# Six weight units ahead of the expert stage's first gather, four behind it, in a one-core encoder layer

## Chip, cores and metric

The kernel runs on one core of one Trainium2 chip. The metric is the device time of one execution in microseconds (us): the median over repeated executions without a profiler. Lower is better.

## What is computed

One post-norm encoder layer in float32 over 512 tokens of width 1024: a mixer of three branches, then a mixture of experts. Only the second half matters here:

```python
def route(h2, router_w, router_b):
    scores = jax.nn.sigmoid(h2 @ router_w)
    ...                       # one of 8 groups per token, the 2 best experts inside it
    return expert, w / jnp.sum(w, axis=-1, keepdims=True)

def expert_block(args):       # for each expert, its tokens' rows
    xblk, e = args
    act = jax.nn.silu(xblk @ w1[e]) * (xblk @ w3[e])
    return act @ w2[e]
...
h = layer_norm(alpha * h + mix, ln_mix_g[l], ln_mix_b[l])
ffn = moe_ffn(h, router_w, router_b, moe_w1[l], moe_w3[l], moe_w2[l])
h = layer_norm(alpha * h + ffn, ln_ffn_g[l], ln_ffn_b[l])
```

There are 32 experts; w1 and w3 are 1024 x 512 each and w2 is 512 x 1024, so an expert has 6 MB of weights and all of them 192 MB.

## The kernel before

The program is a row of blocks (front, mLSTM, DeltaNet, back). The function `back` holds the end of the mixer, the routing and the expert stage. Five engines each run an instruction stream of their own, in the order of the code, and meet at semaphores: TensorE (PE), VectorE (DVE), ScalarE (ACT), GpSimd (POOL), and SyncE (SP), which issues most transfers.

**Weights.** `weight_units` cuts the weights into 192 units of 1 MB (half of w1, w3 or w2 of one expert). Its order is w1, w1, w3, w3 of expert 0; then w1, w1, w3, w3 of expert 1 and w2, w2 of expert 0; then the same for experts 2 and 1, and so on. Unit q lands in room q % 12 of the tile `wraw`. So units 0 and 1 are w1 of expert 0, 2 and 3 its w3, 4 to 7 are w1 and w3 of expert 1, 8 and 9 are w2 of expert 0, and 10 and 11 are w1 of expert 2. `first_weights` (L1739 to L1742) issues units by number; rooms 6 to 11 hold the mixer's data before, which is why they are filled late. From unit 12 on `sync_program` (L1744 to L1759) issues a unit once its room's last reader is done.

**Expert stage.** The h2 rows (LN output, the experts' input) are stored to a DRAM tensor `h2_dram`, 128 tokens at a time: three tiles by SP (L1997), the last by ACT (L2137, semaphore `last_out`), after DVE has written it (L2208). The trace calls that tensor `h_dram`, as it does the other of its kind. DVE writes each expert's list of row numbers, `rows_all` (L2309, semaphore `rows_done`). POOL waits for the three stores, for `last_out` and for `rows_done` (L2405 to L2407), and then gathers the rows of experts 0 and 1 with indirect transfers (L1763, semaphores `gathered[0]` and `gathered[1]`), and of expert e+2 when PE has taken expert e. PE turns the gathered rows (L1792); ACT and DVE split them into a high and a low part (`xs`, L1873 and L1929) and do the same with each w1 and w3 unit (`whi` L1868 by ACT, `wlo` L1925 by DVE, three buffers each); PE multiplies both parts (L1808, L1809); then h1 and h3 are turned and summed (L1816, L1823, L1935, L1939), act = silu(h1) * h3 is made (L1943), and PE multiplies by w2 straight from `wraw` (L1836). w2 of expert e-1 runs inside expert e's turn. POOL scatters the result to `y_dram` (L1769).

After experts 0 and 2 (`between`, L2356) DVE also works out what happens to experts with more than 64 tokens (`spare_rows`, L2313 on, and `spare_experts`, L2337 on), in its own stream ahead of the next product.

Of the kernel before, what the change touches and what calls it, by code (L numbers as in the profile page):

```python
# [1572 lines left out]
def weight_units(count):  # L1573

    units = []
    for e in range(count + 1):
        if e < count:
            units += [("w1", e, 0), ("w1", e, 1), ("w3", e, 0), ("w3", e, 1)]
        if e >= 1:
            units += [("w2", e - 1, 0), ("w2", e - 1, 1)]  # L1580
    return units
# [11 lines left out]
def back(nc, sem, sb, pb, cn, v):  # L1593
# [10 lines left out]
    with st:  # L1604
# [102 lines left out]
        S = Signals()  # L1707
# [19 lines left out]
        def wait(eng, count, value):  # L1727

            if value > 0:
                eng.wait_ge(count.sem, count.base + value)  # L1730
# [8 lines left out]
        def first_weights(sp, places):  # L1739
            for q in places:  # L1740
                which, e, half = weight_units(NE)[q]
                sp.dma_start(raw[:, q, :], dram[which][e][:, half * HALF:(half + 1) * HALF]).then_inc(S.w_in[q].sem, 16)  # L1742

        def sync_program(sp, S, count, expert, begun, between=None):  # L1744
            units = weight_units(count)
            for q, (which, e, half) in enumerate(units):
                if q < begun:
                    continue
                if q >= NRAW:
                    before, eb, hb_ = units[q - NRAW]  # L1750
                    if before == "w2":
                        wait(sp, S.w2_used, 2 * eb + hb_ + 1)
                    else:
                        wait(sp, S.lo_done, split_unit(eb, before, hb_) + 1)
                sp.dma_start(raw[:, q % NRAW, :], expert(sp, dram[which], e)[:, half * HALF:(half + 1) * HALF])\
                    .then_inc(S.w_in[q % NRAW].sem, 16)
                if between is not None:
                    between(q)
# [22 lines left out]
        def all_scattered(eng, S, count):  # L1781
            for i in range(2):
                wait(eng, S.scattered[i], 16 * ((count + 1 - i) // 2))
# [179 lines left out]
        def blocks_left(eng):  # L1963
            eng.wait_ge(over_ready, 1)
            return eng.value_load(flag[0:1, 0:1], min_val=0, max_val=OVER)
# [5 lines left out]
        with nc.Block() as block:  # L1971
            @block.sync
            def _(sp):
                for row, col in ((v["ln_mix_g"], gcol), (v["ln_mix_b"], bcol)):
                    sp.dma_start(col, row.rearrange("o (p k) -> (o p) k", k=KT)).then_inc(col_in, 16)
                for c in range(KT):
                    sp.dma_start(sig[:, c, :], v["kept_dram"][0, c]).then_inc(kept_in[c // 2], 16)
                    sp.dma_start(merged[:, c, :], v["kept_dram"][1, c]).then_inc(kept_in[c // 2], 16)
                    if c not in (1, 5):
                        continue  # L1980
                    half = c // 4
                    sp.dma_start(wo[:, half, :, :], w_out.rearrange("(k p) n -> p k n", p=P)[:, :, half * 512:half * 512 + 512]).then_inc(wo_in[half], 16)
                sp.dma_start(lng, v["ln_mix_g"].to_broadcast([P, DM])).then_inc(ln_in, 16)
                sp.dma_start(lnb, v["ln_mix_b"].to_broadcast([P, DM])).then_inc(ln_in, 16)
                first_weights(sp, range(2))
                sp.wait_ge(branch_done, KT)
                for t in range(NT):
                    sp.dma_start(h2[:, t, :], v["h_dram"][t * P:(t + 1) * P, :]).then_inc(h_in[t], 16)
                for t in range(NT):
                    if t == NT - 1:  # L1990
                        sp.wait_ge(out_done, 2 * NT - 1)
                        first_weights(sp, (2, 3, 8, 9))
                        sp.wait_ge(out_done, 2 * NT)
                        first_weights(sp, (4, 5, 6, 7, 10, 11))
                    else:
                        sp.wait_ge(h2_ready, t + 1)
                        sp.dma_start(v["h2_dram"][t * P:(t + 1) * P, :], h2[:, t, :]).then_inc(h2_out, 16)  # L1997

                def between(q):
                    if q == 6 * 8:  # L2000
                        sp.wait_ge(over_ready, 1)
                        sp.dma_start(gf, v["ln_ffn_g"].to_broadcast([P, DM])).then_inc(lnf_in, 16)
                        sp.dma_start(bf, v["ln_ffn_b"].to_broadcast([P, DM])).then_inc(lnf_in, 16)

                sync_program(sp, S, NE, lambda eng, w, e: w[e], NRAW, between)
                left = blocks_left(sp)
                with sp.If(left > 0):
                    all_scattered(sp, S, NE)
                    sync_program(sp, S2, OVER, further, 0)
                    all_scattered(sp, S2, OVER)  # L2010
                all_scattered(sp, S, NE)
                for t in range(NT):
                    sp.dma_start(yr[:, t, :, :], v["y_dram"].rearrange("(s q) d -> s q d", q=2)[t * P:(t + 1) * P, :, :]).then_inc(y_in[t], 16)
                for t in range(NT):
                    sp.wait_ge(o_ready, t + 1)
                    sp.dma_start(v["out"][t * P:(t + 1) * P, :], yr[:, t, 0, :]).then_inc(out_stored, 16)
                sp.wait_ge(out_stored, 16 * NT)
# [435 lines left out]
```

## Time and profile before

| | |
|---|---|
| median of 3 executions | 1339.78 us (1339.38 to 1341.02) |
| the profiled execution, its own time | 1348.41 us |
| span of its instructions | 1346.6 us |
| mean granted TensorE clock | 0.952 |
| PE busy (share of span) | 1218.8 us (91%) |
| DVE, ACT, POOL busy | 813.4, 608.3, 172.8 us |
| HBM read, written | 269.13 MB, 18.89 MB |

The span is from the first to the last instruction of the profiled execution. PE's busy time is of pipelined matmuls, so a busy PE need not be a fast one. All times in rows below are microseconds from the start of the span.

### The profile page before, as it was taken

Reading aid. Unit: us, or ns where it says so; the run is one execution under the profiler, and the core shown is the slowest. Engines: PE = TensorE matmul, PEld = TensorE weight load, DVE = VectorE, ACT = ScalarE, POOL = GpSimd, SP = SyncE. Lnnn points to the kernel's source line nnn. Section 1 sums busy time; section 2 is a strip of 40 time slices with the busy share of each in tenths; the row PEclk is TensorE's granted clock in tenths of the full one; section 3 lists DMA queues with packets and bytes.
Section 4 is the critical chain, followed back from the end, with each engine's and each line's share of the span. In section 5 each row is a group of like instructions: output and inputs, shape, how many; then the busy total and the mean of one; then the engine's idle time right before and its main releaser. Section 6 shows DMA issues by size and latency. Waiting matters only on the chain.

```text
span 1346.6 us, 14600 instructions
## 1 busy us (share of the span) xinstructions
PE 1218.8 (91%) x5514; PEld 853.4 (63%) x5514; DVE 813.4 (60%) x1021; ACT 608.3 (45%) x777; POOL 172.8 (13%) x180
## 2 busy tenths in 40 slices
PE   4999998989999999898898399999999999999990
PEld 3788866766778687776377355566665555655540
DVE  7787842774444445336654486666666666666636
ACT  6354435544314223123222265566666666666632
POOL 1000250022223123120000001111111111111000
PEclk8999988989999999898899599999999999999995
DMA  6323321121212212211744789999999999999904
GB/s 239 95 76 112 126 63 40 45 81 55 79 40 63 79 37 59 63 40 51 272 177 172 293 304 361 358 399 404 398 403 399 399 395 392 401 399 395 377 7 191
DMA packets 97180, 280.67 MB, mean 208 GB/s; under 512 B 8904, under 2 KB 58696, under 8 KB 71888
## 3 DMA queue, kind: packets, MB, share of 16 engines
q1 hardware_dynamic: 91840, 270.74, 54.1%
q0 software_dynamic: 5120, 8.40, 1.9%
q8 instruction: 46, 0.75, 0.2%
q10 hardware_dynamic: 144, 0.52, 0.1%
q14 instruction: 30, 0.25, 0.0%
HBM read 269.13 MB, written 18.89 MB: 214 GB/s over the span
## 4 chain that ended last, share of the span: by engine, by line
PE 46%; DVE 2%; DMA 2%; issue 1%; ACT 1%; POOLq 0%; DVEq 0%; SPq 0%
PE yb L1836 17%; PE hb L1808 9%; PE hb L1809 9%; PE hb L2042 3%; PE tx L1792 2%; PE hb L2025 2%; PE gb L1823 1%; PE gb L1816 1%; PE yb L2042 1%; DMA h_dram<-h 1%; DMA xg<-h_dram,rows_all 1%; PE tx L2062 1%; PE yb L2025 1%; DVE yr L2386 0%; DVE h L2376 0%
## 5 line engine op out<-in xcount | busy, mean ns | idle before, releaser
L1925 DVE TENSOR_TENSOR wlo<-wraw,whi 128x2048 fp32r<-128x2048 f32 x127 | 285.3, 2286 | 29.4 <-ACT whi L1868 29.4
L1868 ACT ACTIVATE whi<-wraw 128x2048 fp32r<-128x2048 f32 x128 | 241.0, 1908 | 34.9 <-PE hb L1809 34.9
L1836 PE MATMUL yb<-wraw,act_t 128*64 128x512 f32 x512 | 230.9, 605 | 5.9 <-issue 5.9
L1808 PE MATMUL hb<-whi,xs 128*128 128x512 f32 x512 | 211.3, 413 | 1.7 <-DVE xs L1929 1.5
L1809 PE MATMUL hb<-wlo,xs 128*128 128x512 f32 x512 | 202.2, 395 | 0.0
L1229 PE MATMUL gate_ps<-h_part,gws 128*128 128x512 f32 x576 | 160.3, 418 | 3.3 <-ACT h L1378 3.1
L1836 PEld LDWEIGHTS yb<-wraw,act_t 128*64 128x64 f32 x512 | 68.5, 139 | 142.8 <-issue 140.9
L368 PE MATMUL pj<-h_part,wsplit 128*128 128x512 f32 x528 | 127.6, 401 | 0.0
L1808 PEld LDWEIGHTS hb<-whi,xs 128*128 128x128 f32 x512 | 97.3, 190 | 45.3 <-issue 27.3
L1229 PEld LDWEIGHTS gate_ps<-h_part,gws 128*128 128x128 f32 x576 | 104.7, 191 | 32.1 <-issue 12.7
L368 PEld LDWEIGHTS pj<-h_part,wsplit 128*128 128x128 f32 x528 | 100.0, 190 | 25.3 <-issue 3.9
L1894 ACT ACTIVATE ys<-yb 64x512 f32<-64x512 f32 x64 | 34.4, 586 | 178.9 <-PE yb L1836 178.9
L1809 PEld LDWEIGHTS hb<-wlo,xs 128*128 128x128 f32 x512 | 97.2, 190 | 18.1
L1935 DVE TENSOR_REDUCE s<-gb 128x256 f32<-128x512 f32 x32 | 22.1, 691 | 129.9 <-PE gb L1816 129.9
L1769 POOL DMA_INDIRECT y_dram<-ys,rows_all x32 | 29.4, 919 | 475.1 <-ACT ys L1894 460.3
L1439 DVE TENSOR_TENSOR gws<-h,gws 128x1024 fp32r<-128x1024 f32 x24 | 30.5, 1275 | 56.3 <-ACT gws L1358 56.3
L1239 PE MATMUL branch_ps<-yT,h 128*128 128x512 f32 x128 | 61.7, 610 | 0.0
L1792 PE MATMUL tx<-cst,xg 64*128 64x64 f32 x256 | 35.1, 278 | 14.9 <-DMA xg<-h_dram,rows_all 14.9
L1792 PEld LDWEIGHTS tx<-cst,xg 64*128 64x128 f32 x256 | 30.6, 199 | 26.1 <-DMA xg<-h_dram,rows_all 15.1
L1569 POOL TENSOR_TENSOR ot<-mt,cst 128x512 f32<-128x512 f32 x32 | 43.8, 1370 | 0.0
L702 DVE SCALAR_TENSOR_TENSOR cv<-raw,sml,cv 128x512 f32<-128x512 f32 x48 | 36.1, 752 | 1.7
L1763 POOL DMA_INDIRECT xg<-h_dram,rows_all x32 | 30.3, 947 | 45.0 <-issue 29.6
(386 smaller groups left out, 1749.5 us busy)
## 6 DMA issues: line engine op xcount, KB each, us to landing
wraw<-in_moe_w SPq DMA_DIRECT2D x192, 1024.0 KB, 9.9
h<-in_w_in SPq DMA_DIRECT2D x24, 512.0 KB, 4.6
kTok<-in_w_in SPq DMA_DIRECT2D x6, 1024.0 KB, 5.7
vTok<-in_w_in SPq DMA_DIRECT2D x6, 1024.0 KB, 6.5
h<-in_w_in SPq DMA_DIRECT2D x4, 1024.0 KB, 5.4
h<-in_w_branch SPq DMA_DIRECT2D x16, 256.0 KB, 2.8
kept_dram<-h SPq DMA_DIRECT2D x16, 256.0 KB, 2.2
wraw<-in_w_out SPq DMA_DIRECT2D x2, 2048.0 KB, 11.8
```

Of the source, the lines that this page charges most:

```text
L368: last = pe.matmul(pj[n % 3][:, :], w_part[c % 2][a][:, k, m * P:(m + 1) * P], h_part[b][:, k, :], start=(k == 0 and a + b == 0), stop=(k ...
L1229: last = pe.matmul(gate_ps[:, :], gw_part[g % 2][a][:, k, :], h_part[b][:, k, :], start=(k == 0 and a + b == 0), stop=(k == KT - 1 and a = ...
L1239: last = pe.matmul(branch_ps[:, :], bw[b % 2][:, k, :], yT[:, r, k, :], start=(k == 0), stop=(k == NH - 1))
L1569: pool.tensor_tensor(ot[:, i % 2, :, :], mt[:, m % 4, :, :], bc(cn(f"level{d}_{LEVELS[l]}"), 1, NH), ALU.mult).then_inc(ot_ready, 1)
L1792: last = pe.transpose(tx[:, k * SLOTS:(k + 1) * SLOTS], xg[:, e % 2, k::KT], ident[0:SLOTS, 0:SLOTS])
L1808: pe.matmul(bank[:, :], lhs, whi[:, u % NSPLIT, cols], start=(half == 0 and kk == 0), stop=False)
L1809: last = pe.matmul(bank[:, :], lhs, wlo[:, u % NSPLIT, cols], start=False, stop=(half == 1 and kk == 3))
L1836: last = pe.matmul(yb[c][0:SLOTS, :], act_t[:, k, :], raw[:, room, cols], start=(k == 0), stop=(k == FT - 1))
L1868: act.activation(whi[:, u % NSPLIT, :], raw[:, room, :], ACT.Copy).then_inc(S.hi_done.sem, 1)
L1925: dve.tensor_tensor(wlo[:, u % NSPLIT, :], raw[:, room, :], whi[:, u % NSPLIT, :].bitcast(F32), ALU.subtract).then_inc(S.lo_done.sem, 1)
L2025: last = pe.matmul(yp[c % 3][:, :], h2[:, k, c * P:(c + 1) * P], yT[:, 0, k, :], start=(k == 0), stop=(k == NH - 1))
L2042: last = pe.matmul(yp[n % 3][:, :], merged_part[a][:, k, t * P:(t + 1) * P], wo_part[b][:, half, k, :], start=(k == 0 and a + b == 0), sto ...
```

## The change

SP's stream in the last part of `back`. Before, units 2, 3, 8 and 9 are issued after PE's last but one projection is done, and units 4, 5, 6, 7, 10 and 11 after the last. Now units 2, 3 and 8 go at the first of these points and 4, 5 and 6 at the second; SP then waits until the first gather has landed, and issues units 7, 9, 10 and 11 behind it.

```diff
                 for t in range(NT):
                     if t == NT - 1:
                         sp.wait_ge(out_done, 2 * NT - 1)
-                        first_weights(sp, (2, 3, 8, 9))
+                        first_weights(sp, (2, 3, 8))
                         sp.wait_ge(out_done, 2 * NT)
-                        first_weights(sp, (4, 5, 6, 7, 10, 11))
+                        first_weights(sp, (4, 5, 6))
+                        wait(sp, S.gathered[0], 16)
+                        first_weights(sp, (7, 9, 10, 11))
                     else:
                         sp.wait_ge(h2_ready, t + 1)
                         sp.dma_start(v["h2_dram"][t * P:(t + 1) * P, :], h2[:, t, :]).then_inc(h2_out, 16)
```

SP's stream around the change, the kernel before. A name in brackets is the first one that the number of the semaphore had in the program: `gate_ln` stands for `out_done` here and `ln_in` for `lo_done`, that of a `wlo` unit. "x5" are five instructions in a row.

```order
L1997 DMA h_dram<-h 128x1024 [waits a_turned] x3
L1742 DMA wraw<-in_moe_w 128x2048 [waits gate_ln]
L1742 DMA wraw<-in_moe_w 128x2048 x3
L1742 DMA wraw<-in_moe_w 128x2048 [waits gate_ln]
L1742 DMA wraw<-in_moe_w 128x2048 x5
L1755 DMA wraw<-in_moe_w 128x2048 [waits ln_in] x8
```

The same place in the changed kernel:

```order
L1999 DMA h_dram<-h 128x1024 [waits a_turned] x3
L1742 DMA wraw<-in_moe_w 128x2048 [waits gate_ln]
L1742 DMA wraw<-in_moe_w 128x2048 x2
L1742 DMA wraw<-in_moe_w 128x2048 [waits gate_ln]
L1742 DMA wraw<-in_moe_w 128x2048 x2
L1742 DMA wraw<-in_moe_w 128x2048 [waits moe_gathered0]
L1742 DMA wraw<-in_moe_w 128x2048 x3
L1755 DMA wraw<-in_moe_w 128x2048 [waits ln_in] x8
```

The first bunch has one unit less and the second three less; these four stand behind a wait for the gather, and the units of `sync_program` follow behind them as before.

POOL's stream, which has the gather that SP now waits for, is the same in both kernels but for line numbers (the changed kernel's is shown; the bracket of four names is h2_out, last_out, rows_done and the zeroed tile, `x_in3` is x_turned, `x_in2` y_ready):

```order
L2405 MEMSET xg 64x1024 [waits gate_ln]
L2405 MEMSET xg 64x1024
L1763 DMA xg<-h_dram,rows_all 64x1024 [waits h_turn_copied,rows_zero,h_turned,pool_done]
L1763 DMA xg<-h_dram,rows_all 64x1024
L1763 DMA xg<-h_dram,rows_all 64x1024 [waits x_in3] x2
L1769 DMA y_dram<-ys,rows_all 1024x1024 [waits x_in2]
```

Nothing of POOL's stream moved, and nothing of PE's, DVE's or ACT's.

## Rows read from the trace of the kernel before

**Rows 1.** The chain of work that ended last, around the stage's begin: start, us, what.

```profile
743.47 0.68 DVE small_a L2291 x2
744.29 1.30 DVE h L2208
745.61 8.96 DMA h_dram<-h
754.78 0.60 issue
755.62 8.17 DMA xg<-h_dram,rows_all
763.84 1.15 PE tx L1792 x8
765.02 0.61 ACT xs L1873
765.64 0.70 DVE xs L1929
766.48 0.77 PE hb L1808
```

**Rows 2.** Busy time by stretch: stretch, its length, PE busy, clock, DMA share, GB/s.

```profile
740.00:745.00 5.00, 1.80 (x6) 0.50 1.01 419
745.00:750.00 5.00, 1.94 (x16) 0.50 1.00 410
750.00:755.00 5.00, 0.00 (x0) 0.50 1.02 421
755.00:760.00 5.00, 0.00 (x0) 0.50 1.01 421
760.00:765.00 5.00, 1.14 (x8) 0.50 0.44 122
765.00:770.00 5.00, 3.52 (x8) 0.50 0.08 21
1000.00:1280.00 280.00, 280.00 (x1085) 1.00 1.00 394
```

**Rows 3.** The chain in the steady part, one expert's w2 products to the next's.

```profile
1175.63 7.01 PE yb L1836 x16
...
1192.22 7.01 PE yb L1836 x16
```

**Rows 4.** The stores of h2 rows: SP's three, then ACT's one, each with its landing.

```profile
L1997 SPq DMA_DIRECT2D h_dram<-h x3: 319/320/320, 700.6 to 726.5; - x3
DMA to landing us min/median/max: 2.6/2.6/3.0
...
L2137 ACTq DMA_DIRECT2D h_dram<-h x1: 352/352/352, 745.6 to 745.6; - x1
DMA to landing us min/median/max: 9.0/9.0/9.0
```

**Rows 5.** The gathers of experts 0, 1 and 2, each with its landing.

```profile
L1763 POOL DMA_INDIRECT xg<-h_dram,rows_all x1: 1159/1159/1159, 755.6 to 755.6; - x1
DMA to landing us min/median/max: 8.2/8.2/8.2
...
L1763 POOL DMA_INDIRECT xg<-h_dram,rows_all x1: 955/955/955, 757.1 to 757.1; - x1
DMA to landing us min/median/max: 7.5/7.5/7.5
...
L1763 POOL DMA_INDIRECT xg<-h_dram,rows_all x1: 937/937/937, 765.7 to 765.7; - x1
DMA to landing us min/median/max: 2.8/2.8/2.8
```

**Rows 6.** Weight units, issue to landing: the second projection's first two; the tenth; one alone.

```profile
L1742 SPq DMA_DIRECT2D wraw<-in_moe_w x2: 328/382/435, 733.0 to 733.4; - x2
DMA to landing us min/median/max: 10.2/11.3/12.4
...
L1742 SPq DMA_DIRECT2D wraw<-in_moe_w x2: 432/432/432, 734.8 to 735.3; - x2
DMA to landing us min/median/max: 21.0/22.0/23.1
...
L1755 SPq DMA_DIRECT2D wraw<-in_moe_w x1: 328/328/328, 774.6 to 774.6; - x1
DMA to landing us min/median/max: 5.8/5.8/5.8
```

**Rows 7.** DVE in order of time: the row list, and its work just behind it.

```profile
749.34 0.21 DVE L2309 TENSOR_SCALAR rows_all<-cp 64x64 int32<-64x64 f32 x1
749.47 2.27 DVE L1925 TENSOR_TENSOR wlo<-wraw,whi 128x2048 fp32r<-128x2048 f32 x1
```

**Rows 8.** ACT in order of time: two of its reads of weight rooms.

```profile
783.84 1.91 ACT L1868 ACTIVATE whi<-wraw 128x2048 fp32r<-128x2048 f32 x1
...
800.00 1.90 ACT L1868 ACTIVATE whi<-wraw 128x2048 fp32r<-128x2048 f32 x1
```

**Rows 9.** PE in order of time, where it turns expert 1's rows.

```profile
772.50 1.09 PE L1792 MATMUL tx<-cst,xg 64*128 64x64 f32 x8
```

**Rows 10.** The chain where experts 1 and 3 give their w2 products.

```profile
800.50 2.76 issue
803.26 9.75 PE yb L1836 x16
...
840.40 1.89 issue
```

**Rows 11.** DVE in order of time ahead of the first of these.

```profile
801.37 0.49 DVE L2333 TENSOR_TENSOR cst<-cst 128x128 f32<-128x128 f32 x2
802.01 0.69 DVE L1939 TENSOR_REDUCE s<-gb 128x256 f32<-128x512 f32 x1
802.73 0.42 DVE L1943 TENSOR_TENSOR act_t<-sl,s 128x256 f32<-128x256 f32 x1
```

**Rows 12.** Three stretches at the lower clock: stretch, length, PE busy, clock, DMA share, GB/s.

```profile
766.48:771.15 4.67, 4.67 (x11) 0.50 0.27 48
801.87:808.70 6.83, 5.44 (x7) 0.50 0.52 168
842.83:846.24 3.41, 3.41 (x6) 0.50 0.43 99
```

## The prediction, made before the changed kernel ran

> **What bounds the kernel now.** I read the chain of waits first. At the beginning of the expert stage it runs over two transfers, not over an engine [rows 1]: DVE writes the last h2 tile by 745.59, ACT's store of it takes 8.96 us (745.61 to 754.57), POOL starts the first gather at 755.62, that takes 8.17 us (to 763.79), and only then does PE turn expert 0's rows. The view by stretches shows why the two are long: from 740 to 760 the DMA engines are busy without a gap at 410 to 421 GB/s, while PE does nothing from 750 until it turns the rows at 763.84 [rows 1, 2]. What fills them are the weight units that SP had issued before. The same sort of store takes 2.6 to 3.0 us when little else is in flight [rows 4], and the gather for expert 2, issued at 765.75 into idle DMA engines, lands after 2.8 us [rows 5, 2].
>
> From there to the end PE sets the pace: in the steady part the chain is PE alone, 16.59 us from one expert's w2 products to the next (1175.63 to 1192.22) [rows 3], and PE is busy 280 of 280 us between 1000 and 1280 [rows 2]. Every engine's stream hangs on the first gather, so a microsecond taken from its landing is a microsecond of the end, as long as weights are there.
>
> **The change, term by term.** (1) *Less in the way of the store.* Now six units are issued ahead of it instead of ten. They flow one behind another; in the kernel before the fourth, fifth and sixth in line were units 9, 4 and 5, and unit 5, issued at 733.36, landed 12.4 us later, at 745.7 [rows 6]. The sixth is now unit 6 and takes that slot. So when ACT issues the store at 745.61 the queue is all but empty. I take the dearest of the free stores, 3.0 us [rows 4]: landed at 748.6 instead of 754.57.
>
> (2) *What is late next.* POOL also waits for the row list, which DVE ends at 749.34 + 0.21 = 749.55 [rows 7]. That is now the later of the two by 0.9 us; of the store's 6.0 us only 5.0 are worth anything. DVE's list is not moved by the change. Units 12 and 13, which before were issued while the gather stood in the queue, are behind SP's new wait and out of its way too.
>
> (3) *POOL's own delay* from its last wait to the gather was 755.62 - 754.57 = 1.05 us [rows 1]. I keep it: the gather starts at 750.6.
>
> (4) *The gather.* No weights are in flight. Its landing cost is bounded by 2.8 us, the gather in idle engines, and 8.2 us, the one behind weights [rows 5]. The case is that of the former, so 2.8: landed at 753.4. 763.79 - 753.4 = **10.4 us** earlier. I take 10.3, since the first gather's own instruction is 0.2 us longer than the other's (1159 against 937 ns) and half of that may show.
>
> (5) *The added wait.* SP stands from about 734 until the gather lands, and behind it stand units 7, 9, 10 and 11, then 12 and on. What covers that: PE's consumption starts only at the same gather. A unit issued alone lands in 5.8 us, so unit 7 is there at about 753.5 + 5.8 = 759.3. For the rest I use not the full rate but the pace PE itself eats at, 16.59/6 = 2.76 us a unit. Unit 10 is third: 764.8. ACT first reads it for expert 2 at 783.84 [rows 8], which is 773.5 after the shift: 8.7 us to spare. (It is the seventh unit that ACT splits behind the first gather, counted in the order of the code.) Unit 16 is ninth in line: 759.3 + 8 x 2.76 = 781.4, and ACT wants it at 800.00 - 10.3 = 789.7 [rows 8]: 8.3 to spare, the tightest I find. Further on the margin grows, because PE itself stops at 800.5 (2.76 us, then w2 products of 9.75 us in place of 7.01) and at 840.4 (1.89 us) [rows 3, 10]. These stops aren't weights: the act tile that PE wants is finished by DVE at 803.15, late because `spare_rows` stands ahead of it [rows 11]. They move along and stay. Cost of the wait: nothing; if the cover were gone, PE would stand for each microsecond that a unit is late beyond 8.
>
> The DMA engines' idle stretch thus moves from behind the gather (760 to 770: shares 0.44 and 0.08 [rows 2]) to ahead of it, and is about as long, 745.7 to about 755.
>
> (6) *Gather 1* follows gather 0 by 1.5 us and is now at most in the company of unit 7. Even at the loaded 8.2 us [rows 5] it would land at 752.1 + 8.2 = 760.3. PE takes expert 1's rows only behind expert 0's w1 products, at 772.50 [rows 9], so now at 762.2. Nothing.
>
> (7) *The clock.* PE starts its products at half its clock (1.2 GHz of 2.4) in both kernels. Before, 4.67 us of products pass at 0.50 before the clock rises, and two later stops are followed by 6.83 and 3.41 us at 0.50 [rows 12]. Where exactly it rises and falls may come out otherwise once everything is earlier. If it were full from the first product, up to 4.67/2 = 2.3 us would be gained; if the first stretch were as long as the longest, (6.83 - 4.67)/2 = 1.1 us lost; one more fall like the short one costs 3.41/2 = 1.7 us. I take zero.
>
> Sum: -10.3 us. The profiled execution itself took 1348.41 us, 8.6 more than the median; 1348.4 - 10.3 = 1338.1 for a profiled one, and **1339.8 - 10.3 = 1329.5 us** for the median.
>
> **A rule that speaks against it.** What the rows show is a store of 9.0 us beside weights and 2.6 to 3.0 without [rows 4]. The Trainium skill (DMA: Bandwidth & Descriptors, section "Queues, rings and completion order") says that each DMA engine takes turns between the queues that have work, a packet at a time; the store is on ACT's queue, the gather on POOL's, the weights on SP's. By turns, a store would share the engines instead of standing behind ten units, and the sum would be that of rival A, 1.9 us, in place of 10.3. The same section says that a completion increment lands only after all earlier writes of that engine, whatever queue they came from; by that one the trace agrees with the long store.
>
> **Rivals.**
> *A. The weights in the queue are not what made the store and the gather slow; they only share the engines with them.* Sharing costs each its own size once more: 0.52 MB of store and 0.26 MB of gathered rows at 421 GB/s [rows 2] are 1.2 and 0.6 us. The gain would be 1.9 us: 1337.9. For it: three queues, one set of engines. Against: nothing else is there to explain 9.0 against 3.0 and 8.2 against 2.8 us [rows 4, 5]. Chance 4%.
> *B. Half of it:* the gather keeps its 8.2 us for a reason of its own (it is the first, and reads rows just written), and only the store gains: 5.0 us, 1334.8. Against: the gather 10 us later took 2.8. Chance 6%.
> *C. The wait takes the place of the one removed, and it gets slower.* The place is ACT's read of unit 16. The change loses from the point where that unit lands later than 800.00, its old hour, so from a pace of (800.0 - 753.5)/9 = 5.2 us a unit. If each of the nine were to cost the 5.8 us of a unit alone [rows 6], one after the other, unit 16 would land at 753.5 + 9 x 5.8 = 805.7, 16 us late to a read at 789.7, and the end 5.7 us later: 1345.5. Against: units 10 and 11 landed 2.1 + 0.5 = 2.6 us apart (21.0 and 23.1 us after issues 0.5 us apart) [rows 6], and each unit of the steady part has to come in 2.76. Chance 3%.
> *D. The DMA engines are the true bound of the steady part* (share 1.00 over 1000 to 1280 [rows 2]), and an earlier start is given back. Then their idle stretch is only moved, and the end is where it was: 1339.8. Against: they carry 394 GB/s there and 421 when pressed, and PE never waits. Chance 3%.
> *Main case*, clock effects included: 84%, alone 1326.8 to 1332.5.
>
> **Range and chances.** Low end: 2.3 us for the clock and 0.3 for POOL or the gather being quicker: 1326.8. High end: the 1.1 and 1.7 us of the clock and 0.3 us: 1332.6. What this leaves out are A, B, C and D, 16%. A measurement can tell about 0.2%, 2.7 us, from no change. Faster by more: main and B, 90%, less a little for a main case that falls short; within: A and D; slower: C.
>
> **What would show it.** In the trace after: the store lands about 3 us after its issue at 745.6; the gather is issued near 750.6, behind the row list, and lands after about 2.8; SP issues unit 7 just then; DMA idle around 746 to 755; PE's first transpose near 753.5; no wait of ACT or PE for units 7, 9, 10 or 16; the steady 16.59 us unchanged; the clock rising some 4.7 us after the first product. I am wrong if the gather is still over 5 us with empty queues, or if PE stands before expert 0's w2 products or ACT before expert 2's w1.

## The result, and the profile after

The changed kernel took 1334.19 us (median of 12 executions, 1331.15 to 1338.88) beside 1340.25 us for the kernel before, measured with it: a ratio of 0.9959 (95% interval 0.9945 to 0.9972), which is 5.5 us less; the two medians are 6.1 us apart. The forecast was 10.3 us less, in a range that ended at 1332.6, so the time lies outside it. The direction was right; the gain forecast was nearly double the one that came.

The trace after shows the first half of the forecast at once. The chain of waits around the stage's begin, start, us, what, answers to [rows 1] (lines behind the edit are two higher than before):

```profile
738.11 1.29 DVE h L2210
...
741.03 2.20 DVE wlo L2309
743.52 0.60 issue
744.36 4.95 DMA xg<-h_dram,rows_all
749.35 1.15 PE tx L1792 x8
...
751.99 0.77 PE hb L1808
```

The store has left the chain; in its place stands DVE, which finishes one `wlo` unit and then the row list. From the last h2 tile's instruction to PE's first turned row it takes 749.35 - 738.11 = 11.2 us, where it took 763.84 - 744.29 = 19.6. I call this stretch "the stage's begin" below. The store by itself, with its landing, answers to [rows 4], and the first gather to [rows 5]:

```profile
L2139 ACTq DMA_DIRECT2D h_dram<-h x1: 352/352/352, 739.4 to 739.4; - x1
DMA to landing us min/median/max: 2.6/2.6/2.6
...
L1763 POOL DMA_INDIRECT xg<-h_dram,rows_all x1: 2237/2237/2237, 744.4 to 744.4; - x1
DMA to landing us min/median/max: 4.9/4.9/4.9
```

The store is as quick as SP's. The gather is not as quick as the 2.8 us taken for it, and POOL's instruction for it takes 2237 ns where it took 1159. By stretch, with PE's, PEld's, DVE's, ACT's and POOL's busy time, clock, DMA share and GB/s, the DMA engines' pause now lies around the store and the gather, and then they are full, as they were throughout from 740 to 760 in [rows 2]:

```profile
740.00:745.00 5.00, 1.94 (x16) 1.78 (x16) 4.97 (x6) 0.00 (x0) 0.64 (x1) 0.50 0.27 108
745.00:750.00 5.00, 0.65 (x6) 0.65 (x7) 0.56 (x1) 0.00 (x0) 2.55 (x2) 0.50 0.20 60
...
755.00:760.00 5.00, 5.00 (x23) 3.88 (x23) 2.46 (x2) 3.98 (x3) 0.31 (x1) 0.87 1.02 399
```

The whole list of what PE waited for from the gather to 1300 (total us, times, longest) has no weight unit late and the two stops of [rows 10] as they were (the three waits at L1836):

```profile
PE tx L1792 <- DMA xg<-h_dram,rows_all: 6.6, 1, 6.6
PE yb L1836 <- issue: 5.9, 3, 2.8
PE hb L1808 <- DVE xs L1929: 1.5, 1, 1.5
PE gb L1823 <- ACT hc L1883: 0.7, 1, 0.7
```

Two things don't fit. The spans of the two traces differ by 1346.6 - 1332.1 = 14.5 us and not by 8.3; 6.2 us of that (744.29 against 738.11) lie ahead of the change. And the timed executions differ by 5.5, less than the 8.3 of the stage's begin. So the next question is how much one execution differs from the next.

### The profile page after: what moved, and what is told of

It is laid out like the page before. It is cut to its first block, busy times and chain, and to the rows that moved or that the text cites. A ratio compares the mean times of both kernels' runs of the same rounds, so it can differ in the third digit from the quotient of the medians.

```text
span 1332.1 us, 14600 instructions
## 1 busy us (share of the span) xinstructions
PE 1212.5 (91%) x5514; PEld 849.2 (64%) x5514; DVE 813.3 (61%) x1021; ACT 608.5 (46%) x777; POOL 174.2 (13%) x180
## 4 chain that ended last, share of the span: by engine, by line
PE 46%; DVE 3%; DMA 1%; issue 1%; ACT 1%; POOLq 0%; DVEq 0%; SPq 0%
PE yb L1836 17%; PE hb L1808 9%; PE hb L1809 9%; PE hb L2044 3%; PE tx L1792 2%; PE hb L2027 2%; PE gb L1823 1%; PE gb L1816 1%; PE yb L2044 1%; PE tx L2064 1%; PE yb L2027 1%; DVE yr L2388 0%; DVE h L2378 0%; DMA xg<-h_dram,rows_all 0%; DMA yr<-y_dram 0%
## 5 line engine op out<-in xcount | busy, mean ns | idle before, releaser
L1836 PE MATMUL yb<-wraw,act_t 128*64 128x512 f32 x512 | 230.8, 604 | 5.9 <-issue 5.9
L1836 PEld LDWEIGHTS yb<-wraw,act_t 128*64 128x64 f32 x512 | 68.5, 139 | 142.7 <-issue 140.9
L1808 PEld LDWEIGHTS hb<-whi,xs 128*128 128x128 f32 x512 | 97.3, 190 | 45.3 <-issue 27.3
```

Of the source, the lines that this page charges most:

```text
L1808: pe.matmul(bank[:, :], lhs, whi[:, u % NSPLIT, cols], start=(half == 0 and kk == 0), stop=False)
L1836: last = pe.matmul(yb[c][0:SLOTS, :], act_t[:, k, :], raw[:, room, cols], start=(k == 0), stop=(k == FT - 1))
```

## The experiments

Twelve runs, of ten kernels, were made in three jobs, each beside the kernel before on its own chip. "Begin" is the stage's begin in that kernel's trace.

| kernel | begin, us | median, us | ratio to before (95%) |
|---|---|---|---|
| before_again | 18.9 | 1340.66 | 0.9991 (0.9967 to 1.0016) |
| after_again | 10.7 | 1335.60 | 0.9952 (0.9933 to 0.9971) |
| tail_only | 14.7 | 1338.22 | 0.9975 (0.9958 to 0.9993) |
| hold_store | 15.3 | 1336.15 | 0.9958 (0.9939 to 0.9978) |
| eight_ahead | 11.3 | 1334.16 | 0.9956 (0.9936 to 0.9976) |
| low1_late | 9.8 | 1331.25 | 0.9922 (0.9894 to 0.9949) |
| before_spare | 19.2 | 1334.03 | 0.9944 (0.9923 to 0.9966) |
| before_spare2 | 19.2 | 1335.20 | 0.9955 (0.9936 to 0.9974) |
| after_spare | 10.6 | 1326.76 | 0.9891 (0.9865 to 0.9917) |
| after_spare2 | 10.8 | 1325.93 | 0.9884 (0.9856 to 0.9912) |
| both | 9.7 | 1325.05 | 0.9872 (0.9843 to 0.9901) |
| both_warm | 9.8 | 1325.84 | 0.9878 (0.9848 to 0.9907) |

**The kernel before again, and the changed one.** No edit.

> The kernel before, unchanged, once more, with a second trace and five rounds against itself. Two theories for the gap between the traces (span 14.5 us shorter, of which 6.2 us lie ahead of the change) and the timed medians (5.5 us). Luck of the clock: the time of this kernel against itself is 1.000 with single executions several us apart, and the second trace puts the end of the last h2 tile (744.29 in the first) some us elsewhere, with fewer or other stretches at 0.50 ahead of it. A stage that varies: the stretch from that instruction to the first gather's landing, 19.5 us in the first trace, comes out nearer 17 us in the second.

> The changed kernel, unchanged. If the stage's gain is what its trace shows, the stretch from the last h2 tile's instruction to the gather's landing is again 11.2 us and the time is 0.994 of the kernel before (8 us less). If the first measurement's 5.5 us is right, 0.996. The first gather's instruction on POOL should again take 2.2 us, not 1.2.

The second trace of before has the last h2 tile at 737.93 in place of 744.29, with the same instructions ahead of it; the second of the changed kernel has it at 744.59. So the 6.2 us ahead of the change have nothing to do with it. They go with the clock: in the two late traces 58.5 and 58.6 us before that point ran at 0.50, in the two early ones 42.8 and 43.3. The stretch up to that point, in the first and the second trace of before (length, busy time and count of PE, PEld, DVE, ACT and POOL, clock, DMA share, GB/s), has the same 3434 products with 6.1 us more of busy PE:

```profile
0.00:744.29 744.29, 676.93 (x3434) 527.84 (x3434) 419.89 (x701) 271.72 (x445) 113.07 (x116) 0.96 0.29 95
0.00:737.93 737.93, 670.79 (x3434) 524.25 (x3434) 419.85 (x702) 271.61 (x445) 113.04 (x116) 0.97 0.30 97
```

The timed executions say the same. A span and a mean granted clock are known for each, and 2 x (1 - clock) x span is the time spent at half clock; within each kernel it goes with the execution's time (correlation 0.85 over 193 executions). So luck of the clock is the theory that holds. The begin itself hardly varies; it was 18.9 and 10.7 us in the second traces (four traces with before's order of issue give 18.9 to 19.6, four with the changed one and its DVE order 10.6 to 11.2). The second trace of before, same view as [rows 1]:

```profile
737.93 1.30 DVE h L2208
...
739.25 9.04 DMA h_dram<-h
...
749.34 7.41 DMA xg<-h_dram,rows_all
...
756.80 1.16 PE tx L1792 x8
```

By the means of these traces the begin is worth 19.2 - 10.9 = 8.3 us, and the two timings of the changed kernel agree on less.

**Which wait was worth what.** In `tail_only` all ten units go ahead, and only what follows waits for the gather:

```diff
                         first_weights(sp, (4, 5, 6, 7, 10, 11))
+                        wait(sp, S.gathered[0], 16)
```

> The kernel before with one edit: all ten units are issued as before, but SP waits for the first gather ahead of units 12 and 13, which were issued at 749.45 and 751.77, before the gather (755.62). The store still stands behind ten units (9 us). If the gather waits for whatever is queued at its issue, only unit 11 is left in front of it (lands 758.3): gather in 4 to 5 us in place of 8.2 and 7.4, the end 3 to 4 us earlier (0.997). If the gather's length is its own or comes from units queued long before, no change.

In `hold_store` SP waits for the store only:

```diff
-                        wait(sp, S.gathered[0], 16)
+                        sp.wait_ge(last_out, 16)
```

> The changed kernel, but SP waits only for the last store's landing, not the gather's, before it issues units 7, 9, 10 and 11. This parts the two waits removed. By the prediction's terms the store keeps its gain (the gather is issued 5.0 us earlier than in the kernel before), but the gather shares the engines with four units issued some 2 us before it: if a transfer stands behind everything queued, it takes about 2.8 + 4 units x 2.5 - 2 = over 8 us and the stage gains only the store's 5 us or less. If queues take turns and a small transfer only shares, it takes 3.5 to 5.5 us and nearly all of the changed kernel's gain stays.

The first gather in each, with its landing, `tail_only` first:

```profile
L1763 POOL DMA_INDIRECT xg<-h_dram,rows_all x1: 1157/1157/1157, 751.5 to 751.5; - x1
DMA to landing us min/median/max: 3.3/3.3/3.3
```

```profile
L1763 POOL DMA_INDIRECT xg<-h_dram,rows_all x1: 2237/2237/2237, 745.1 to 745.1; - x1
DMA to landing us min/median/max: 9.0/9.0/9.0
```

Holding back two units, 12 and 13, takes the gather from the 7.4 to 8.2 us of before's order down to 3.3 and saves 4.5 us of the begin, more than half of the change. Letting four units go in the two microseconds ahead of it makes it 9.0 us, of which 1.1 are POOL's longer instruction. The begin is 3.9 us shorter than before's even so, by the store. So both waits were real, and weights in the engines made both; rival A, whose fair share was 0.6 us for the gather, is out for it.

The gather's length goes with the number of loads still under way at its issue. Counted by their landings it was three or four in the four traces with before's order of issue, four in `hold_store`, one in `tail_only`, and none in the changed kernel. The last two units of `hold_store`, with their landings:

```profile
L1742 SPq DMA_DIRECT2D wraw<-in_moe_w x2: 432/542/652, 744.2 to 744.7; - x2
DMA to landing us min/median/max: 10.9/12.1/13.4
```

`eight_ahead` has unit 9 in the first bunch and 7 in the second again (not shown), and behind the gather only two:

```diff
-                        first_weights(sp, (7, 9, 10, 11))
+                        first_weights(sp, (10, 11))
```

> The changed kernel with eight units ahead of the store and two (10 and 11) behind the gather. In the changed kernel the queue is empty when the store is issued; here two units are left in it, some 5 us of work. If a store is slow in proportion to what stands in the queue, it takes 4 to 6 us, 1 to 3 beyond the row list, and the stage 12 to 13 us in place of 11: ratio 0.997. If any weights beside it cost it the full 9 us, the stage takes 15 or more. If it takes fair turns with them, it takes under 4 us, the row list still comes last, and nothing changes.

Its store and first gather:

```profile
L2139 ACTq DMA_DIRECT2D h_dram<-h x1: 352/352/352, 739.5 to 739.5; - x1
DMA to landing us min/median/max: 5.6/5.6/5.6
```

```profile
L1763 POOL DMA_INDIRECT xg<-h_dram,rows_all x1: 1155/1155/1155, 746.1 to 746.1; - x1
DMA to landing us min/median/max: 3.4/3.4/3.4
```

The store takes 5.6 us, between 2.6 with an empty queue and 9.0 with all. It ends 1.6 us behind the row list, and yet the begin is 11.3 us, where 12 to 13 were expected and the changed kernel's four traces average 10.9. The later start costs 1.7 us, and 1.2 of them come back in the gather: its instruction takes 1155 ns here. The next experiment says why.

**DVE and POOL.** `low1_late` changes the order of two DVE instructions of the changed kernel:

```diff
-            low(1)
             x_low(0)
+            low(1)
```

> The changed kernel with one edit: DVE makes the second wlo unit after expert 0's xs low part instead of before it, so that DVE is idle while POOL writes the first gather's descriptors. Theory one, DVE's 2.27 us instruction with two SBUF inputs keeps POOL from working: the gather's instruction falls from 2.24 to about 1.16 us, the landing comes 1.1 us earlier, the time is about 1 us (0.1%) under the changed kernel's. Theory two, the first gather is slow for a reason of its own (cold code): the instruction stays at 2.2 us and the time does too. In both the moved 2.3 us of DVE is hidden behind PE's first products at half clock (4.6 us).

DVE and POOL in order of time (start, us; in brackets the idle time before), first the changed kernel's, whose POOL instruction starts at 744.36 [see its gather above]:

```profile
743.16 0.21 DVE L2311 TENSOR_SCALAR rows_all<-cp 64x64 int32<-64x64 f32 x1
743.29 2.27 DVE L1925 TENSOR_TENSOR wlo<-wraw,whi 128x2048 fp32r<-128x2048 f32 x1
```

and the same place in `low1_late`:

```profile
745.10 0.21 DVE L2311 TENSOR_SCALAR rows_all<-cp 64x64 int32<-64x64 f32 x1
746.30 1.15 POOL L1763 DMA_INDIRECT xg<-h_dram,rows_all  x1 [15.79 <-DVE rows_all L2311]
```

With DVE idle the instruction takes 1.15 us; with DVE's subtraction under way it ends at 746.60, that is 1.04 us after DVE does (743.29 + 2.27 = 745.56), as if it had hardly begun before. Theory one holds. In the kernel before, the first gather came so late that DVE had long been done. The clash can be seen in its fourth gather, though, and more clearly in that of `after_again`, whose DVE and POOL lines are:

```profile
763.53 2.29 DVE L1925 TENSOR_TENSOR wlo<-wraw,whi 128x2048 fp32r<-128x2048 f32 x1 [2.33 <-ACT whi L1868]
765.12 1.51 POOL L1763 DMA_INDIRECT xg<-h_dram,rows_all  x1 [6.96 <-PE tx L1792]
```

Its instruction ends at 766.63, 0.81 us after the subtraction (765.82). In nine of the traces the fourth gather begins 0.2 us or more before the end of such a subtraction, and each time its instruction ends 0.80 to 0.82 us after it and takes 1.01 to 1.52 us. The gathers of the steady part, which begin beside none, take 0.94. DVE is not held up in return: its next subtraction, which begins at 765.82 with the gather's instruction still running, takes the usual 2.29 us. The Trainium skill (SBUF — State Buffer, section "SBUF: two separate sides") describes this: DVE and GpSimd have a pair of ports in common, and a DVE instruction with two SBUF inputs holds it against a GpSimd one that reads SBUF until it ends. The gather's instruction reads the row list there. By that rule, the trace agrees to about 0.1 us: 745.56 + 1.15 is 746.71. The time fell by 3.6 us (1.5 to 5.9 by resampling, 8 executions against 24), more than the 1.1 of the begin; the rest is not explained. The same edit on top of the next one is worth 1.4 us (`both` against the two runs of `after_spare`), with 4 executions too few to tell it from nothing.

**The two stops.** `before_spare` and `after_spare` move DVE's extra work in each kernel to where DVE waits for PE:

```diff
+                if between is not None:
+                    between(e)
                 if e < count:
                     sum_h1(e)
                 low(4 * e + 5)
-                if between is not None:
-                    between(e)
```

> The changed kernel with one edit: DVE does its spare-expert work of experts 1 and 3 ahead of summing h1, where it waits for PE some 4.4 us, and no longer between that and the next product. If the two stops of PE (2.76 and 1.89 us at the w2 products of experts 1 and 3) are DVE's lateness alone, both shrink to under 0.5 us, and no stretch at clock 0.50 follows them: 4.6 us for the stops and up to 4.4 for the clock, so a time of 1326 to 1331 where the changed kernel had 1334.2. If they are something else (weights, the scatter), the time stays at 0.996 of the kernel before.

> The kernel before with the same DVE edit. It tells what the change is worth once nothing behind the first gather stops PE. Theory one, the stage gains its 8.2 us (19.2 to 11.0 us from the last h2 tile to PE's first turned row, mean of two traces each) and the missing 2 us of the timed result are clock lost at the two stops: then the changed kernel with this edit is about 8 us under this one. Theory two, the change gives 2 us back somewhere else: the distance stays at 5.5 to 6 us. Its own time: 1340 less 5 to 8.

> The kernel before with the spare-expert work early, once more, beside the next one on the same chip: 1334 us as in its first measurement, 19.2 us from the last h2 tile to PE's first turned row.

> The changed kernel with the spare-expert work early, once more. The first pair was 7.3 us apart, each side known to about 2 us. If clock lost at PE's two stops had eaten part of the change, the pair is again 7 to 9 us apart with the stops gone; if the change is worth less in itself, 5.5 to 6.5.

What PE waited for in `after_spare`, from the gather on: the two stops are gone from L1836 (what is left there is the last expert's).

```profile
PE yb L1836 <- issue: 1.3, 1, 1.3
```

The distances between the pairs are 1334.03 - 1326.76 = 7.3 us and 1335.20 - 1325.93 = 9.3 us. With all executions of each kernel together, the change is worth 8.5 us without the stops (median; 7.7 to 10.5 by resampling the 19 and 12 executions) and 5.9 us with them (4.5 to 7.4, 84 and 24 executions). The begins differ by 8.4 and 8.2. So without the stops the change gives all of its stage's gain, and with them it is some 2.6 us short (1.1 to 5.1 by resampling).

Not every kernel with the stops is short. Against the same executions of before, `hold_store` gains 4.6 us where its begin is 3.9 shorter, and `low1_late` 9.5 where it is 9.4; `tail_only` gains 2.5 of 4.5 and `eight_ahead` 6.6 of 7.9. Each of these gains is known to 2 or 3 us.

How time can be lost at a stop, the traces show by example. In the second trace of before no lower clock follows the stop at expert 1, and its w2 products take 7.05 us; in the changed kernel's first trace they take 9.64:

```profile
793.15 2.76 issue
795.90 7.05 PE yb L1836 x16
```

```profile
785.85 2.76 issue
788.61 9.64 PE yb L1836 x16
...
825.64 1.89 issue
```

The stop is the same 2.76 us in both. The stretches of the changed kernel at the lower clock (length, PE busy, clock, DMA share, GB/s), which answer to [rows 12]:

```profile
751.99:756.28 4.29, 4.29 (x10) 0.50 1.01 412
787.00:793.83 6.83, 5.22 (x7) 0.50 1.01 419
827.96:831.37 3.41, 3.41 (x5) 0.50 0.41 99
```

Eight traces have before's DVE order at the stops. Five have a stretch at 0.50 behind expert 1's stop: one of before's two (6.83 us), both of the changed kernel's (6.83 and 3.41), and those of `tail_only` and `eight_ahead` (6.83 each); `before_again`, `hold_store` and `low1_late` have none. The kernels whose traces have none are also the ones that are not short, but eight traces are too few to say that the changed kernel falls more often than before does.

The timed executions point the same way. Time at half clock averages 107.2 us for before and 103.4 for the changed kernel, though the changed one saves some 7 to 10 us of it in the stretch at the stage's begin, where PE mostly waits (27.3 and 23.9 us in place of 34.1 and 34.1). So the rest of the changed kernel has more of it. For the two kernels without stops it is 104.6 and 90.1, and there the stretch at the begin gives only 3.4 of the 14.5 us (27.3 in place of 30.7). Where the other 11 are saved is not shown: in the four traces of these kernels part of the difference lies ahead of the change (45.9 and 46.9 us at 0.50 against 39.7 and 46.1), where it can only be luck. Some of the pair's 8.5 us may be luck of that kind.

**Both edits, and a warmer PE.** `both` has the two DVE edits in the changed kernel. `both_warm` adds:

```diff
                 last.then_inc(rows_summed, 1)
+                for i in range(11):
+                    pe.matmul(yb[1][:, 0:P], ones, ident, start=True, stop=True)
```

> The changed kernel with both DVE edits, the second wlo unit late and the spare-expert work early. If they are independent, 1.1 to 1.5 us under the changed kernel with the spare edit alone, and the fastest of all kernels here: 1324 to 1330, ratio 0.989 to 0.992.

> Both DVE edits, and PE runs eleven idle 128x128 float32 products of two constants into a free bank behind the row list's products, some 4 us in which it otherwise waits for the gather; the output is not touched by them. It sizes the clock term: in the kernels so far PE's first products of the stage run at clock 0.50 for 4 to 6 us. If PE's being busy ahead of them raises the clock earlier, they run at 0.50 for 0 to 2 us and PE's first w2 product comes up to 2 us sooner: 1323 to 1325 beside 1325 for both edits alone. If the clock does not come earlier, the time is the same, or longer by what the products get in the way (under 1 us).

`both` has the lowest median, 1325.05 us or 0.9872 of the kernel before, but by less than its 4 executions can tell from `after_spare`. In `both_warm` the extra products raised the clock at 747.58, too early. It fell again at 751.00, 1.5 us after the gather had landed (749.48) and 1.1 us before the first product (752.12) (stretch, length, PE busy, clock, DMA share, GB/s):

```profile
747.58:751.00 3.42, 2.09 (x17) 1.00 0.48 119
751.00:757.82 6.82, 5.70 (x14) 0.50 0.99 383
```

The stage's first products still ran at 0.50 until 757.82, and the time did not change. This one settles nothing about what a clock raised at the right moment would be worth.

## Why the prediction was wrong, step by step

- **(1) The store** was right: 2.6 us where 3.0 was taken, and the sixth unit out of its way.
- **(2) and (3)**: the row list is what comes last (743.37), and POOL starts the gather 0.99 us behind it (1.05 forecast). Right.
- **(4) The gather failed in size.** 2.8 us was taken; the four traces with the changed order and DVE's old one have 4.3 to 4.9. Of the mean excess of 1.8 us, 1.1 is POOL's instruction lengthened by DVE's; the term only asked what was in the DMA queues and not what DVE would be doing at the new hour. [Rows 7] had it: a 2.27 us instruction from 749.47, beside a gather put at 750.6. The other 0.6 us is there even with DVE idle and engines empty (3.4 to 3.5 us in four kernels). Of it 0.2 is the first gather's longer instruction (1.16 us against 0.94), of which the sum had taken half; the cause of the rest is open.
- The trace of before used for the sum was at the long end, 19.6 us where four traces average 19.2: 0.4 us.
- **(5) The added wait cost nothing**, as forecast. Unit 7 landed 5.2 us after its issue (5.8 taken), unit 16 at 762.69 + 13.2 = 775.9, and ACT read it at 785.36, 9.5 us later (8.3 forecast). Rivals C and D didn't come; DMA share was 0.95 between 1000 and 1280 and the steady part unchanged (1160.93 to 1177.52, 16.59 us between w2 products).
- **(6) Gather 1**: right. It landed before PE asked for it.
- **(7) The clock, taken as zero, is where the rest was most likely lost.** The 4.29 us of first products at half clock was as forecast (4.67 before). But over many executions the change gives some 2.4 us less than the begin does, near the whole 2.8 us (1.1 and 1.7) that the prediction had put on its high side.

10.3 less 1.8 and 0.4 is 8.1, about the 8.3 of the begins. The 2.4 us from there to the 5.9 measured over all executions is what is left over, not a term measured by itself. The range was too narrow since it let the clock spend its high side but left the gather 0.3 us, where the two rows that bounded it said 2.8 and 8.2.

Rival A's rule, that queues take turns, is not simply refuted. The store with ten units ahead took 9.0 us and not the 12.7 in which the last of them landed, and in `hold_store` the gather landed at 754.15, before units 10 and 11 did. Small transfers do pass the queue, only at far worse than even shares: by rival A's sum the store would have taken 1.2 us more than alone, and it took 6.4 more. Why the shares are so uneven is open. The prediction named a second rule, of increments that land only after earlier writes; no run here tests it by itself.

That the missing 2.4 us are lost to the clock at the stops is argued and not shown: it rests on the two pairs and on mean clocks. That it is the changed kernel's timing that makes the clock fall there more often than before's was not tested by itself, and luck ahead of the change is not excluded for a part of it.

## What to carry over

Keep a short transfer that everything waits for out of the company of bulk ones, on both sides of its issue: here holding back the two units issued just before the gather saved 4.5 us, and holding back the four issued ahead of the store about as much. When a wait shrinks, look at what every engine does at the new hour, above all DVE beside a GpSimd transfer. And where the clock can fall at a stop behind the edit, try the edit without the stop too, with ten and more executions of each: the same change measured 5.9 us with two stops of PE behind it and 8.5 without.

## What the runs showed of the hardware

- One kernel's executions spread over 11 us (1337.32 to 1348.87 us for before in one job), and two traces of it differ by 6.4 us at the same instruction; the late one had 58.5 us at clock 0.50 until then, the early one 42.8.
- A GpSimd indirect transfer's instruction took 2.24 us beside a DVE subtraction of two SBUF tiles and 1.15 us without; nine later ones that began during such a subtraction ended 0.80 to 0.82 us after it, and DVE's next subtraction was not lengthened by them.
- The first gather took 3.4 to 3.5 us with engines empty and DVE idle, 3.3 with one 1 MB load unfinished at its issue, and 7.4 to 9.0 with three or four.
- A 0.5 MB store took 2.6, 5.6 and 9.0 us with none, two and four to five 1 MB loads unfinished ahead of it.
